# A hybrid RG-LRU and Conformer layer: gates of the last three blocks as three products of rounded parts, own tokens' loads together, reciprocal square roots as exp(-ln/2), new orders

### What is the reference?

```python
xn = rms_norm(x, pre_g)
u = jnp.einsum('btd,de->bte', xn, w_in)
xr, gr, cv_v, cv_g, gc = jnp.split(u, [...], axis=-1)              # 1024 columns each
xr, rg_buf_new = causal_dwconv(xr, rg_buf, rg_cw, rg_cb)           # 4 taps
r = sigmoid(einsum('bthi,hij->bthj', xh, w_a) + b_a)               # xh: xr in 16 heads of 64
i = sigmoid(einsum('bthi,hij->bthj', xh, w_x) + b_x)
log_a = -8.0 * r * softplus(-lam)
a, bx = exp(log_a), sqrt(-expm1(2.0 * log_a)) * (i * xr)
h_t = a_t * h_(t-1) + bx_t                                         # scan over the tokens
y_r = h * silu(gr)
v = causal_dwconv(cv_v * sigmoid(cv_g), cv_buf, cv_cw, cv_cb)      # 31 taps
v = silu(layer_norm(v, cv_lg, cv_lb))
y_c = (v @ cv_w2 + cv_b2) * silu(gc)
y = x + rms_norm(concat([y_r, y_c]) @ w_out, post_g)
```

### What does the change do?

From block 5 on, `gate_chunk` multiplies rounded parts: high weights by high and by low data, and low weights by high data, each 348 columns wide, instead of f32 matmuls of 174 columns. The parts are made by `gate_high` and `rg_high` (ScalarE) and `gate_low` and `rg_low` (VectorE). The two loads of the core's own tokens follow each other, the second strip of the first pair is loaded ahead of the first chunk, and the first strip in halves. The reciprocal square roots, made by Sqrt on ScalarE and a reciprocal on VectorE, become Ln and Exp with a scale of -0.5 on ScalarE, with the table set that holds both. The orders of the loads and of all engines' work are new; among them, gc 6 and gc 7 stand ahead of the wor items, and the residual's load behind pair 27. The first lines of the diff shown here are the new constant and tiles; the long order lists are cut.

```diff
+SPLIT0 = 5
...
+    gate_h = new("gate_h", [2, P], F32R)
...
+    rg_l = new("rg_l", [2, L], F32R)
...
+    rg_h = at("rg_h", [2, L], F32R, a_at)
+    gate_l = at("gate_l", [KT, P], F32R, gate_at)
...
             def load_first_strip(h):
-                sp.dma_start(ring[:, 0, h], w_pairs[0, :, h]).then_inc(first_strip if h == 0 else ring_loaded[0], 16)
+
+                if h == 0:
+                    for q in range(2):
+                        half = slice(HALF * q, HALF * (q + 1))
+                        sp.dma_start(ring[:, 0, 0, half], w_pairs[0, :, 0, half]).then_inc(first_strip[q], 16)
+                else:
+                    sp.dma_start(ring[:, 0, 1], w_pairs[0, :, 1]).then_inc(ring_loaded[0], 16)
...
             load_own(0)
+            load_own(1)
             load_par()
-            load_own(1)
-            load_lam()
             load_first_strip(0)
+            load_first_strip(1)
             load_first_chunk(0)
             load_first_chunk(1)
-            load_first_strip(1)
             load_pair(1)
+            load_lam()
             load_first_weights(0)
             load_chunk(1)
             load_pair(2)
+            load_pair(3)
+            load_keep()
             load_chunk(2)
-            load_pair(3)
             load_first_weights(1)
             load_pair(4)
+            load_pair(5)
+            load_xw(1)
             load_gates()
-            load_pair(5)
-            load_keep()
+            load_xw(2)
             load_pair(6)
             load_pair(7)
             load_pair(8)
-            load_xw(1)
+            load_xw(3)
             load_pair(9)
-            load_xw(2)
-            load_xw(3)
             load_pair(10)
             load_pair(11)
             load_pair(12)
@@ -337,9 +353,9 @@
             load_last_strips()
             load_pair(25)
             load_pair(26)
-            load_residual()
             load_pair(27)
             store_states()
+            load_residual()
             load_pair(28)
...
                 p = PAIR_NUMBER[pair]
-                if item == IN_ITEMS[0]:
-                    pe.wait_ge(first_strip, 16)
-                else:
+                if item != IN_ITEMS[0]:
                     pe.wait_ge(ring_loaded[p % N_RING], 16 * (p // N_RING + 1))
                 for k in range(kt):
                     if item == IN_ITEMS[0]:
+                        if k % HALF == 0:
+                            pe.wait_ge(first_strip[k // HALF], 16)
                         pe.wait_ge(xn_done, k + 1)
                     if item == W2_ITEMS[0] and k % HALF == 0:
...
                 if n == 0:
                     pe.wait_ge(gatew_loaded, 32)
-                    pe.wait_ge(rs_inverse, NCH)
-                if i == 0:
+                    pe.wait_ge(rs_log, NCH)
+                if i == 0 and c < SPLIT0:
                     pe.wait_ge(rtaps, RPAD * (c + 1))
+                elif i == 0:
+                    pe.wait_ge(gw_lo, c - SPLIT0 + 1)
+                    pe.wait_ge(rg_lo, c - SPLIT0 + 1)
                 if n > 0:
                     pe.wait_ge(gates_read, 4 * n)
                 if c == KT - 1 and i == 0:
-                    pe.wait_ge(ln_root, 1)
+                    pe.wait_ge(ln_log, 1)
                 banks = GATE_BANK if c < KT - 1 else LAST_GATE_BANK
-                for t in range(2):
-                    for head in range(2):
-                        r = slice(64 * head, 64 * head + 64)
-                        mm = pe.matmul(ps[:, banks[head], t * HCH:(t + 1) * HCH], gate_w[r, c],
-                                       rg_x[r, c % 2, i * CH + t * HCH:i * CH + (t + 1) * HCH], start=True, stop=True)
+                heads = [slice(64 * head, 64 * head + 64) for head in range(2)]
+                if c < SPLIT0:
+                    for t in range(2):
+                        for head, r in enumerate(heads):
+                            mm = pe.matmul(ps[:, banks[head], t * HCH:(t + 1) * HCH], gate_w[r, c],
+                                           rg_x[r, c % 2, i * CH + t * HCH:i * CH + (t + 1) * HCH], start=True, stop=True)
+                else:
+                    parts = ((gate_h[:, c % 2], rg_h), (gate_h[:, c % 2], rg_l), (gate_l[:, c], rg_h))
+                    for t, (w, x) in enumerate(parts):
+                        for head, r in enumerate(heads):
+                            mm = pe.matmul(ps[:, banks[head], 0:CH], w[r], x[r, c % 2, cols(i)], start=t == 0, stop=t == 2)
                 mm.then_inc(gates, 1)
...
             warm_up(10)
             own_sums(0)
             own_sums(1)
-            warm_up(5)
+            warm_up(8)
             in_item(("g", 0))
             in_item(("v", 0))
             in_item(("g", 1))
             in_item(("v", 1))
+            x_part(0, 0, 0)
             chunk_sum(0)
-            x_chunk(0, 0)
+            x_part(0, 0, 1)
             in_item(("g", 2))
+            x_part(0, 1, 0)
             in_item(("v", 2))
-            x_part(0, 1, 0)
+            x_part(0, 1, 1)
             in_item(("g", 3))
+            in_item(("v", 3))
             chunk_sum(1)
-            x_part(0, 1, 1)
+            chunk_sum(2)
             x_chunk(0, 2)
-            chunk_sum(2)
-            in_item(("v", 3))
             in_item(("g", 4))
-            in_item(("v", 4))
             x_chunk(1, 0)
             x_chunk(1, 1)
-            x_part(1, 2, 0)
+            x_chunk(1, 2)
             gate_chunk(0, 0)
-            x_part(1, 2, 1)
...
-            gate_chunk(4, 0)
-            x_chunk(6, 0)
-            x_part(6, 1, 0)
             gate_chunk(4, 1)
             in_item(("v", 7))
+            in_item(("gr", 4))
+            x_part(6, 0, 0)
             gate_chunk(4, 2)
-            in_item(("gr", 4))
-            x_part(6, 1, 1)
+            x_part(6, 0, 1)
+            x_chunk(6, 1)
             x_chunk(6, 2)
+            gate_chunk(5, 0)
             in_item(("gr", 5))
-            gate_chunk(5, 0)
             in_item(("gc", 0))
+            gate_chunk(5, 1)
+            x_chunk(7, 0)
+            gate_chunk(5, 2)
             in_item(("gc", 1))
-            gate_chunk(5, 1)
             in_item(("gr", 6))
-            x_part(7, 0, 0)
-            gate_chunk(5, 2)
-            x_part(7, 0, 1)
             x_chunk(7, 1)
-            x_part(7, 2, 0)
+            x_chunk(7, 2)
             gate_chunk(6, 0)
-            x_part(7, 2, 1)
             in_item(("gr", 7))
+            gate_chunk(6, 1)
             in_item(("gc", 2))
-            gate_chunk(6, 1)
             in_item(("gc", 3))
+            gate_chunk(6, 2)
             in_item(("gc", 4))
-            gate_chunk(6, 2)
+            ln_early_means()
             in_item(("gc", 5))
+            in_item(("gc", 6))
+            in_item(("gc", 7))
             wor_item(0)
+            ln_means()
             wor_item(1)
             wor_item(2)
-            in_item(("gc", 6))
-            ln_early_means()
-            ln_means()
             wor_item(3)
-            in_item(("gc", 7))
+            ln_variances()
             wor_item(4)
-            ln_variances()
-            gate_chunk(7, 0)
             wor_item(5)
             wor_item(6)
+            gate_chunk(7, 0)
             wor_item(7)
             gate_chunk(7, 1)
...
-            def rs_sqrt():
-                act.wait_ge(rs_inverse, NCH)
-                A(rs[:, :], rs[:, :], ACT.Sqrt).then_inc(rs_root, 1)
+            def rs_scale():
+                for i in range(NCH):
+                    act.wait_ge(chunk_summed, i + 1)
+                    A(rs[:, cols(i)], ps[:, RS_BANK[i], 0:CH], ACT.Ln).then_inc(rs_log, 1)
+                act.wait_ge(rs_log, NCH)
+                A(rs[:, :], rs[:, :], ACT.Exp, scale=-0.5).then_inc(rs_done, 1)
...
+            def gate_high(c):
+                if c == SPLIT0:
+                    act.wait_ge(gatew_loaded, 32)
+                if c >= SPLIT0 + 2:
+                    act.wait_ge(gates, NCH * (c - 1))
+                A(gate_h[:, c % 2], gate_w[:, c].rearrange("p m n -> p (m n)"), ACT.Copy).then_inc(gw_hi, 1)
+
+            def rg_high(c):
+
+                act.wait_ge(rtaps, RPAD * (c + 1))
+                if c > 1:
+                    act.wait_ge(h_done, c - 1)
+                A(rg_h[:, c % 2], rg_x[:, c % 2], ACT.Copy).then_inc(rg_hi, 1)
...
-            def own_sqrt():
+            def own_scale():
+
                 act.wait_ge(own_sum, 2)
-                A(rs_own[:, :], ps[:, SUM_BANK, 0:VW], ACT.Sqrt, bias=eps[:, :]).then_inc(own_root, 1)
+                A(rs_own[:, :], ps[:, SUM_BANK, 0:VW], ACT.Ln, bias=eps[:, :]).then_inc(own_log, 1)
+                act.wait_ge(own_log, 1)
+                A(rs_own[:, :], rs_own[:, :], ACT.Exp, scale=-0.5).then_inc(own_rs, 1)
...
-            def ln_sqrt():
+            def ln_scaling():
                 act.wait_ge(ln_var, 1)
-                A(ln_rs[:, :], ps[:, SUM_BANK, W:2 * W], ACT.Sqrt, bias=eps[:, :]).then_inc(ln_root, 1)
```

(293 more changed lines are left out.)

240 lines of the change are left out of this document (91 added, 149 removed).

### What does the profiler show before the change?

How to read it: one execution, slowest core, us unless ns; L and a number is a source line. 1 busy time by engine, 2 the same in 40 slices (tenths; PEclk the granted TensorE clock), 3 DMA queues, 4 the chain that set the end, 5 groups by cost and what they waited for, 6 DMA issues and landing times.

```text
span 262.3 us, 4539 instructions; the slowest of 8 cores (256.8 to 262.3 us)
## 1 busy us (share of the span) xinstructions
PE 244.2 (93%) x1730; PEld 231.5 (88%) x1730; DVE 222.4 (85%) x465; ACT 176.4 (67%) x282; POOL 26.2 (10%) x48
## 2 busy tenths in 40 slices
PE   8659998999999999999999999999999869999990
PEld 8559997999999899999999999999999868999980
DVE  1798599999999999999999999999999995690025
ACT  2542795160999799969977789786979993920240
POOL 0000000000004022002114002004102100110000
PEclk9979999999999999999999999999999988999997
DMA  7999999468044000009730022440153199789502
GB/s 166 325 279 320 334 330 260 159 210 270 3 174 149 1 0 2 0 2 271 242 130 0 1 71 91 160 162 0 37 207 120 35 250 335 244 292 282 236 0 85
DMA packets 11508, 40.89 MB, mean 156 GB/s; under 512 B 3168, under 2 KB 5344, under 8 KB 7904
## 3 DMA queue, kind: packets, MB, share of 16 engines
q1 hardware_dynamic: 11488, 40.62, 48.4%
HBM read 39.92 MB, written 0.70 MB: 155 GB/s over the span
## 4 chain that ended last, share of the span: by engine, by line
PE 73%; DMA 11%; DVE 9%; ACT 3%; SPq 2%; issue 1%; DVEq 0%; ACTq 0%
PE ps L363 33%; PE ps L386 11%; PE ps L387 10%; PE ps L388 10%; DMA raw<-x_stream 8%; PE ps L412 7%; DMA ring<-w_pairs 3%; DVE conv L1095 3%; DVE xl L1067 2%; DVE rg_x L1131 1%; PE ps L422 1%; ACT sq L652 1%; DVE rs L1058 1%; PE ps L482 1%; PE ps L480 1%
## 5 line engine op out<-in xcount | busy, mean ns | idle before, releaser
L363 PE MATMUL ps<-xn,ring 128*128 128x136 f32 (+1 forms) x512 | 72.6, 298 | 4.1 <-DMA ring<-w_pairs 2.9
L363 PEld LDWEIGHTS ps<-xn,ring 128*128 128x128 f32 x512 | 68.8, 192 | 7.2 <-issue 3.4
L1095 DVE SCALAR_TENSOR_TENSOR conv<-vin,par,conv 128x136 f32<-128x136 f32 x240 | 70.2, 353 | 0.0
L386 PE MATMUL ps<-xh,wh 128*128 128x348 f32 x192 | 63.9, 333 | 0.0
L387 PE MATMUL ps<-xl,wh 128*128 128x348 f32 x192 | 61.7, 321 | 0.0
L388 PE MATMUL ps<-xh,wl 128*128 128x348 f32 x192 | 61.5, 320 | 0.0
L386 PEld LDWEIGHTS ps<-xh,wh 128*128 128x128 f32 x192 | 36.0, 188 | 2.4 <-issue 2.0
L701 ACT ACTIVATE ra<-ps,derived 64x348 f32<-64x348 f32 x48 | 26.1, 544 | 16.7 <-PE ps L412 15.9
L387 PEld LDWEIGHTS ps<-xl,wh 128*128 128x128 f32 x192 | 36.1, 188 | 0.2
L388 PEld LDWEIGHTS ps<-xh,wl 128*128 128x128 f32 x192 | 36.1, 188 | 0.0
L1131 DVE SCALAR_TENSOR_TENSOR rg_x<-rg_in,par,rg_x 128x1044 f32<-128x1044 f32 x24 | 31.2, 1298 | 0.0
(11 more groups left out here) (122 smaller groups left out, 315.2 us busy)
## 6 DMA issues: line engine op xcount, KB each, us to landing
ring<-w_pairs SPq DMA_DIRECT2D x23, 1024.0 KB, 9.4
xw<-w_x SPq DMA_DIRECT2D x3, 1024.0 KB, 7.1
ring<-w_pairs SPq DMA_DIRECT2D x4, 768.0 KB, 5.5
raw<-x_stream SPq DMA_DIRECT2D x2, 1392.0 KB, 23.2
ring<-w_pairs SPq DMA_DIRECT2D x3, 512.0 KB, 7.3
raw<-x_stream SPq DMA_DIRECT2D x2, 696.0 KB, 9.4
xw<-w_x SPq DMA_DIRECT2D x2, 512.0 KB, 22.0
own<-x_own SPq DMA_DIRECT2D x2, 332.0 KB, 4.2
```

The source lines that it names most:

```text
L363: mm = pe.matmul(out, ring[:, p % N_RING, h, k], rhs(k), start=start and k == 0, stop=stop and k == KT - 1, skip_group_check=shared)
L386: pe.matmul(out, wh[:, b, k], xh[:, i, k], start=k == 0, stop=False)
L1095: STT(out=conv[:, t], in0=vin[:, t, k:k + W], scalar=par[:, t, P_CW + k:P_CW + k + 1], in1=conv[:, t], op0=ALU.mult, op1=ALU.add).then_inc ...
```

### What were the times without the change?

| | |
|---|---|
| median of 3 runs | 264.68 us (262.4 to 264.93) |
| profiled execution, its own time | 264.23 us |
| its span on the slowest core (core 5) | 262.3 us; the others 256.8 to 260.7 us |
| busy: PE (TensorE matmul) | 244.2 us, 93% of the span |
| busy: DVE (VectorE) | 222.4 us, 85% |
| busy: ACT (ScalarE) | 176.4 us, 67% |
| PE busy in 0 to 14, 14 to 25, 25 to 60 us | 10.26 us, 8.26 us, 33.87 us |
| PE busy in 60 to 200, 200 to 236, 236 to 262.3 us | 139.84 us, 32.72 us, 19.26 us |
| chain that ended last | PE 73%, DMA 11%, DVE 9%, ACT 3% |

### Did it help?

The edit saved 1.5% of the run time.

The changed kernel takes 260.16 us (median of 4 runs, 259.61 to 260.28) against 264.69 us; the ratio is 0.9849, with a 95% interval of 0.9811 to 0.9888. So it is faster by 4.0 us by the ratio and 4.5 us by the medians; the interval allows 3.0 to 5.0 us.

The account below looks back on a forecast made before the run. TensorE was taken to bound the kernel, busy 244.2 of 262.3 us. Gains of 1.5 + 2.3 + 1.0 + 0.6 = 5.4 us off 264.7, less about 0.7 us for new waits, gave 260.0 us, range 256.5 to 264.5.

Parts of the forecast that it names:

- The ring wait in the late part: TensorE's 2.2 us wait at 214 us for a weight pair, covered by six wor items instead of two: 2.3 us saved.
- new waits of the layer norm: Late part: the layer norm chain would bring new waits of about 0.7 us, taken off the summed gain.
- The start: Second strip loaded before the first chunk: half of a 2.9 us wait, plus some of a 1.2 us reciprocal; 1.5 us saved.
- The gates: Nine gate chunks from block 5 on, with rounded matmuls: between -1.8 and +1.5 us, taken as -1.0 us.
- The bound without overlap of the two heads: Rounded gate chunks: six matmuls one after the other take 0.96 us instead of 0.79 us, +1.5 us over nine chunks.
- The copies and subtractions: Last three blocks: each pays 1.06 us on ScalarE and 1.2 us on VectorE; ScalarE has room, VectorE is repaid by lost reciprocals.
- The rival that they delay the last three blocks by 2.3 us each: Taps to gates: TensorE waits, +6.9 us, and heads do not overlap, +1.5; about 268 us; slower by over 1%: 0.10.
- The tail: Behind TensorE's last product: a reciprocal of 1.01 us becomes an exponential of about 0.4 us, -0.6 us.
- The exponentials in the stream: VectorE loses three reciprocals of 2.3 us, which repays it for the subtractions; no separate gain was counted.

### Why the total was right and some of its steps wrong

The change made the kernel 4.5 us faster, 264.69 to 260.16 us, where 260.0 us was predicted. The main cause is that TensorE no longer waits in front of wor 6 for a pair of weights whose load could only start when product gc 7 had freed its buffer. On the slowest core this was 3.9 us, 2.2 us of waiting and 1.7 us of lower clock behind it, where the spans of the slowest cores differ by 4.1 us (262.3 to 258.2). Beside the four cores of the kernel before that did not have this wait it was 3.1 us: from the first gate chunk to the end they took 193.8 us and the slowest core 196.9 us. The rest came out near zero: 0.5 us from the gates, 0.6 us from the tail and some tenths of other waits, against 0.9 us lost at the start. With gc 6 and gc 7 put back among the wor items the changed kernel took 1.0077 of the time of the kernel before, instead of 0.9849; that is more than the wait had cost before, as the put-back order leaves a longer wait (3.8 us on its slowest core).

**The ring wait in the late part: right in kind, too small in size.** The prediction took 2.3 us for it and gave back 0.7 us for new waits of the layer norm, 1.6 us in all. It saw the wait (2.2 us) and its cure (six wor items instead of two behind gc 7). It missed that the granted clock can fall with the wait: on the slowest core the 24 records of wor 6 and 7 took 4.72 us behind it, against 3.05 us for the same records on three other cores of the kernel before, and the mean clock of the stretch from 200 to 236 us was 0.95 before and 1.00 after. With the wait brought back one wor item took 1.55 us ahead of it and 3.09 us behind it, which are the two levels, 2.4 and 1.2 GHz. The Trainium skill, "TensorE: Matmul & The Clock Gate", section "HAM oscillation — how this bites in real kernels", describes a loop in which TensorE waits for a load and the products behind the wait run at half the clock; the trace of the slowest core agrees, with 1.7 us on top of 2.2, and those of the three other cores with the wait (1.2 to 1.8 us) do not show it. The new waits were 0.3 us, not 0.7, and they came with the rounded gates.

**That step also needed the other engines' orders, which the prediction did not ask about.** With gc 6 and gc 7 early in the kernel before, and ScalarE's evictions moved up with them, the ring wait went away on all eight cores, and the kernel was slower all the same, 1.0114 (1.0035 to 1.0193). TensorE waited 1.5 us for the eviction of gc 5, 2.9 us for the layer norm's squares and 0.5 us for its result, and behind the wait of 2.9 us the clock fell on four of the cores; the squares were late because ScalarE could evict gc 6 only when VectorE had used gc 4, behind 23 operations of the convolution. It is shown that the ring wait can be removed without a gain, in these orders; which of the moves on ScalarE and VectorE makes it pay was not taken apart.

**The start: wrong.** The prediction gave 1.5 us to the earlier second strip and the shorter reciprocal root. At the first gate chunk, with the work done by then counted, the changed kernel is 0.9 us behind on its slowest core. The strip's wait of 2.9 us turned into one of 5.4 us for the second pair, as the same bytes still come ahead of that pair; the prediction named this and then counted half the wait as won nevertheless. With the strip behind the first chunk again the x path started at the same time, 25.8 against 26.0 us in the mean of the cores. And the longer wait went with a lower clock: the mean granted clock from 14 to 30 us was 0.79 instead of 0.89, and the two products behind it took 7.3 instead of 4.7 us. The prediction did not count the clock here either, though the kernel before already paid for it: the 48 records behind its wait of 2.9 us took 8.7 us, where 7.1 us would be the full clock's. With 15 matmuls of ones in the wait the clock was 1.00 on seven of eight cores and the x path started 1 us earlier in the mean, yet the kernel's time was 0.9832 of before, the same within the uncertainty, since the slowest core still had 2.8 us of wait and slow products.

**The gates: right in direction, half in size.** Predicted was -1.0 us, between two bounds. A rounded chunk takes 0.67 to 0.69 us against 0.79 us, nine of them 1.0 us. But with the gates in f32 again the cores took only 0.5 us more from the first gate chunk to the end (192.6 to 192.8 against 192.1 to 192.3 us), because the kernel with rounded gates waits 1.4 us between 200 and 236 us and the one without 0.9 us. The ratio was 0.9876, +0.7 us. The bound without overlap of the two heads (0.96 us a chunk) did not come true: the records of a chunk stand in pairs, 0.16 to 0.27 us from one pair to the next. The Trainium skill, "TensorEngine Tiling (Array Packing)", section "Key Properties", says that different tiles can load weights and multiply in parallel; the trace agrees for tiles of 64 rows with rounded operands.

**The copies and subtractions: hidden for the most part.** The rival that they delay the last three blocks by 2.3 us each, about 268 us in all (its own terms add up to 268.7), fell: with the rounded gates taken out, copies and subtractions included, nothing was gained and 0.5 us less of waits was left.

**The tail: right.** Predicted -0.6 us; the reciprocal of 1.01 us became an exponential of 0.33 us, and the tail behind the last product went from 6.9 to 6.3 us. Logarithm and exponential follow each other without a table load between them, as the Trainium skill has it in "ScalarE: Activation LUTs", section "Table sets: the hidden batching unit", where one set holds both; the trace agrees, 0.03 us lie between the two.

**The exponentials in the stream: undervalued.** The prediction saw them as VectorE's relief only. In the new order much hangs on them: with square roots and reciprocals back in it, all cores took 267.3 to 268.8 us, since the x path's first eviction came at 59.6 instead of 53.0 us, behind two reciprocals of 2.3 us, and TensorE waited 4.1 to 5.7 us for it. Other places for the reciprocals were not tried.

So the total was right because errors cancelled, which is luck: 2.4 us too much at the start on the slowest core (1.5 us gained against 0.9 us lost) and 0.5 us too much for the gates, against 2.3 us too little for the late wait (1.6 us net were predicted; of the 5.0 us gained behind the first gate chunk, 0.6 us are the tail's and 0.5 us the gates', which leaves 3.9 us for the late wait and its clock).

### What carries over to other kernels?

Price a wait of TensorE for weights as its length plus, where the granted clock fell, the records behind it at half speed, by comparing them with the same records on another core; and look at all cores from a fixed point of the program, as the slowest sets the time: here four cores of eight had the wait, but they were also 1 to 3 us late before it, and the other four gained 2 us behind the start and had lost nearly as much at the start. The same fixed point shows differences of 0.5 us that the medians hide. A load that moves ahead of another in the same queue saves nothing where the next consumer waits for the sum of the bytes. Moving one engine's work past a blocked buffer can cost more than it saves if the engines that free its inputs and banks are not reordered with it: count, for each moved item, what has to be evicted and used before it.

### What was not expected of the hardware?

The granted clock fell to half after a wait of 2.2 us in front of wor 6 (before, core 5) and of 3.8 us (core 6, with gc 6 and gc 7 put back), but not after waits of 1.2 to 1.8 us at the same place on cores 1, 3 and 6 of before, nor after 3.0 and 3.1 us on cores 4 and 5 with the products put back, where it stayed at 1.00 from 200 to 236 us. The clearest case is the kernel before with gc 6 and gc 7 early and ScalarE's evictions moved up: all eight cores wait 2.9 us for the layer norm's squares, and the wor item behind it takes 1.55 us on cores 2, 3, 5 and 7 and 2.5 to 2.9 us on cores 0, 1, 4 and 6. Cores 2 and 1:

```profile
210.23 0.73 PE L462 MATMUL ps<-zbuf,ones 128*128 128x136 f32 x4 [2.89 <-DVE zbuf L1243]
210.79 1.55 PE L363 MATMUL ps<-sgr,ring 128*128 128x136 f32 x12
```

```profile
211.50 1.07 PE L462 MATMUL ps<-zbuf,ones 128*128 128x136 f32 x4 [2.89 <-DVE zbuf L1243]
212.37 2.92 PE L363 MATMUL ps<-sgr,ring 128*128 128x136 f32 x12
```

A wait of the same length, in the same place of the same program, can cost nothing more than itself, or 1.5 us and more on top.
